# Two one-hot matrices per group of tokens: both by one equality each, the gate multiplied in by another engine

## The chip, the cores and the metric

The kernel runs on one core of one Trainium2 chip. The time is that of the device for one execution, in microseconds; less is better. TensorE (PE) multiplies matrices, VectorE (DVE) and ScalarE (ACT) work on tiles in the on-chip memory SBUF and on TensorE's results in PSUM, GpSimd (POOL) works on SBUF and issues indirect DMAs, SyncE (SP) issues the other DMAs. Engines run side by side and meet at semaphores.

## The reference

Two layers of an encoder for 512 tokens of width 1024. Each layer is a mixer (8 differential attention heads, 8 neighbourhood heads), a layer norm, the PEER feed-forward and a layer norm. The change is in PEER: every token has 8 heads with 16 chosen experts of 16384 each, 128 picks in all, an expert being a pair of keys (e1, e2) out of 128 x 128.

```python
    e1 = jnp.take_along_axis(i1, ci // PEER_TOPK, axis=-1)
    e2 = jnp.take_along_axis(i2, ci % PEER_TOPK, axis=-1)
    idx = e1 * PEER_N_KEYS + e2
    g = jax.nn.softmax(sc, axis=-1)
...
        u = u_tab[ic]
        h = jax.nn.gelu(jnp.einsum('chkd,cd->chk', u, xc).astype(jnp.float32), approximate=False)
        w = (gc * h).astype(x.dtype)
        return jnp.einsum('chk,chkd->cd', w, v_tab[ic])
```

## The kernel before, in words

The first 384 tokens (TD) are computed densely: hidden values of all 16384 experts by matrix products, times a dense table of gates that is zero at the experts that a token didn't choose. The last 128 tokens go another way ("tail"): for each of their 128 picks the row of `peer_u` is gathered by an indirect DMA, one row per partition, and multiplied into x and summed (`dot`, L165); later the rows of `peer_v` are gathered and added.

A layer has the stages project, attend, route, gates and experts, each a block that all engines enter and leave together. `route` leaves, per dense token, the first key, the second key and the gate of its 128 picks in a column: `key1T`, `key2T`, `gateT`, each 128 picks x 384 tokens. `gates` makes the dense table from them. For a token, matrix A (picks x 128) has the gate in the column of the first key, matrix B (picks x 128) has a one in the column of the second key, and A transposed times B is the token's 128 x 128 table of gates. The work goes in units of four tokens (GT = 4); eight units (GU = 8) are a turn; four turns (TPI = 4) are one of three iterations. So a layer has 96 units in 12 turns. The first iteration is written out, the others are a loop.

What each engine does in a turn of `gates`:

- DVE, per unit: four `tensor_scalar` (L1123), one per token, which compare iota with the token's first keys and multiply by the gate in the same instruction, then one `tensor_tensor` equality for B of all four tokens (L1126). Behind unit 4 it makes the low part of the next weight group (`split_u`, L1115). Behind units 0, 2 and, in all but the first iteration, 4 it takes one `dot` (L165) of the tail. With two buffers of A and of B, unit u waits until TensorE has done unit u - 2 (semaphore `g_prod`).
- PE, per unit: four products A, B into a bank (L1162, float32), then six matmuls of the hidden values of a further weight group (L218 to L220), 384 columns each.
- ACT: the high part of the next weight group, the copy of each bank to `gate_stage` (L1201), the Gelu of the hidden values.
- SP: loads of weight groups, stores of hidden values and, every second turn, 4 MB of gates.
- POOL: 36 gathers one behind the other (L155), four at once and each later one as soon as the `dot` four places earlier has freed its slot of the ring (`g_used`).

```python
def gather(nc, pool, a, tail, n):

    if n >= RING:
        pool.wait_ge(tail.used, n - RING + 1)
```

Of the kernel before, what the change touches and what calls it, by code (L numbers as in the profile page):

```python
# [28 lines left out]
ALU = mybir.AluOpType  # L29
# [3 lines left out]
P = 128  # L33
# [1018 lines left out]
def gates(nc, l, a, per, xh, xl, picks, stream, tail, stored, hid_out, gate_scratch, hidden_scratch, sem):  # L1052
# [9 lines left out]
    with ExitStack() as ctx:  # L1062
        m = Mem(nc, ctx)
        A = [m.sb(f"onehot1_{i}", [P, GT, NK]) for i in range(2)]
        B = [m.sb(f"onehot2_{i}", [P, GT, NK]) for i in range(2)]
# [7 lines left out]
        ab_done, g_done, g_moved = sem("g_ab"), sem("g_prod"), sem("g_moved")  # L1073
# [4 lines left out]


# [32 lines left out]
        def _(dve):  # L1112
# [5 lines left out]
            def onehots(i, k, u, free):  # L1118
                if free:
                    dve.wait_ge(g_done, i * (TPI * GU) + (k * GU + u - 1))  # L1120
                for t in range(GT):
                    col = i * (TPI * GU * GT) + ((k * GU + u) * GT + t)
                    nc.vector.tensor_scalar(A[u % 2][:, t, :], iota[:, :], key1[:, bass.ds(col, 1)],  # L1123
                                            gate[:, bass.ds(col, 1)], ALU.is_equal, ALU.mult)
                col = i * (TPI * GU * GT) + (k * GU + u) * GT
                nc.vector.tensor_tensor(B[u % 2][:, :, :], iota[:, None, :].to_broadcast([P, GT, NK]),  # L1126
                                        key2[:, bass.ds(col, GT)][:, :, None].to_broadcast([P, GT, NK]),
                                        ALU.is_equal).then_inc(ab_done, 1)

            xt = per["x"][:, TG, :]  # L1130
            first_dots = U_IN_GATES - (ITERS - 1) * U_A_TURN

            def body(i, first):
# [4 lines left out]
                for k in range(TPI):  # L1138
                    for u in range(GU):
                        onehots(i, k, u, not first or k * GU + u >= 2)  # L1140
                        if u == GU // 2:
                            split_u(i, k + 1)
                        if u % 2 == 0 and u // 2 < a_step:
                            dot(nc, dve, tail, xt, base, k * a_step + u // 2)
# [4 lines left out]
        def _(pool):  # L1149
            for n in range(U_IN_GATES + RING):  # L1150
                gather(nc, pool, a, tail, n)

        @block.tensor
        def _(pe):
            def body(i, first):
                for k in range(TPI):
                    for u in range(GU):
                        pe.wait_ge(ab_done, i * (TPI * GU) + (k * GU + u + 1))
                        if not first or k * GU + u >= 4:
                            pe.wait_ge(g_moved, i * (TPI * GU) + (k * GU + u - 3))  # L1160
                        for t in range(GT):
                            ins = nc.tensor.matmul(bank[u % 4][:, t * NK:(t + 1) * NK], A[u % 2][:, t, :],  # L1162
                                                   B[u % 2][:, t, :], start=True, stop=True)
# [444 lines left out]
```

## Time and profile before

| | |
|---|---|
| median of 3 runs | 3771.78 us (3770.36 to 3776.98) |
| the profiled execution | 3764.4 us, its span 3762.6 us |
| PE busy, DVE busy, ACT busy, POOL busy | 89%, 70%, 33%, 23% of the span |
| mean granted TensorE clock | 0.961 of full speed |
| stage gates, first layer | from 822.8 us to about 1067 us |
| stage gates, second layer | from 2655.8 us to about 2899 us |

A profile shows one execution. Busy time is the time in which an engine runs an instruction. In a timeline a row is an instruction, or a few merged ones (x4), with its start and its duration in us; an instruction may be recorded as started while the one before it drains, so the distance from start to start tells the cadence. In a row, "out<-in" are the tiles written and read; in brackets stand the idle time before it and what ended it. PEclk is the granted TensorE clock as a share of 2.4 GHz.

### The profile page before, as it was taken

The page shows a single profiled execution, that of the slowest core. Times are in us where ns is not written, and L with a number is a line of the kernel's source. Part 1 is how long each engine was busy: PE and PEld are TensorE (multiplying, and loading weights), DVE is VectorE, ACT ScalarE, POOL GpSimd, SP SyncE. Part 2 cuts the span into 40 slices and gives each one's busy share as a digit, 9 for nine tenths or more (in the row PEclk, how much of TensorE's full clock was granted, in tenths as well). Part 3 has the DMA queues.
Part 4 walks back from the last instruction along what each step waited for, and adds up shares of the span by engine and source line. Part 5 has one row for each costly group of instructions (what it writes and reads, how often), then busy time and mean ns, then how long its engine had stood idle before and what let it go on. Part 6 is the DMA issues. An engine that isn't in the chain of part 4 may idle for free. (4 is left out here: it accounts for less than half of the span.)

```text
span 3762.6 us, 49492 instructions
## 1 busy us (share of the span) xinstructions
PE 3357.6 (89%) x17238; PEld 2900.1 (77%) x17238; DVE 2630.6 (70%) x5218; ACT 1224.2 (33%) x1704; POOL 859.5 (23%) x616
## 2 busy tenths in 40 slices
PE   0889979878889999999969988898888999999996
PEld 0775558878889999988847655788888899999885
DVE  0245549989968876768843454699897878766786
ACT  0224433223333333333322344322333333333332
POOL 0021000001125544433311110000111444444332
PEclk9999989989999999999989999999999999999998
DMA  4730012446689988879945100234567989888895
GB/s 67 209 105 1 1 47 78 139 142 234 251 319 344 358 313 277 275 242 352 352 136 130 57 1 1 83 112 140 196 232 274 353 327 355 304 276 263 294 353 193
DMA packets 325330, 769.65 MB, mean 205 GB/s; under 512 B 48662, under 2 KB 203798, under 8 KB 290870
## 3 DMA queue, kind: packets, MB, share of 16 engines
q1 hardware_dynamic: 251446, 499.26, 39.5%
q0 software_dynamic: 73728, 268.47, 19.9%
q8 instruction: 78, 1.28, 0.1%
q14 instruction: 78, 0.64, 0.1%
HBM read 689.02 MB, written 86.51 MB: 206 GB/s over the span
## 5 line engine op out<-in xcount | busy, mean ns | idle before, releaser
L155 POOL DMA_INDIRECT g_ring<-in_peer_u,g_idx x256 | 329.9, 1289 | 1302.6 <-DVE g_ring L165 688.9
L218 PE MATMUL o_bank<-v_hi,w_hi 128*128 128x512 f32 x1536 | 599.3, 390 | 11.9 <-DVE w_lo L1395 11.9
L220 PE MATMUL o_bank<-v_hi,w_lo 128*128 128x512 f32 x1536 | 600.1, 391 | 0.0
L219 PE MATMUL o_bank<-v_lo,w_hi 128*128 128x512 f32 x1536 | 600.0, 391 | 0.0
L155 POOL DMA_INDIRECT g_ring<-in_peer_v,g_idx x256 | 400.6, 1565 | 650.6 <-DVE x_sb L173 600.7
L1380 DVE TENSOR_TENSOR v_lo<-v_raw,v_hi 128x2048 fp32r<-128x2048 f32 x128 | 293.1, 2290 | 211.0 <-ACT v_hi L1321 210.9
L218 PE MATMUL h_bank<-x_hi,ws_hi 128*128 128x384 f32 x1152 | 386.9, 336 | 4.5 <-PEq L1062 4.5
L220 PE MATMUL h_bank<-x_hi,ws_lo 128*128 128x384 f32 x1152 | 387.2, 336 | 0.0
L219 PE MATMUL h_bank<-x_lo,ws_hi 128*128 128x384 f32 x1152 | 386.6, 336 | 0.0
L165 DVE SCALAR_TENSOR_TENSOR g_ring<-g_ring,x_sb 128x1024 f32<-128x1024 f32 x256 | 307.9, 1221 | 91.7 <-DMA g_ring<-in_peer_u,g_idx 90.9
L1321 ACT CAST v_hi<-v_raw 128x2048 fp32r<-128x2048 f32 x128 | 244.8, 1912 | 346.2 <-PE o_bank L220 331.5
L218 PEld LDWEIGHTS o_bank<-v_hi,w_hi 128*128 128x128 f32 x1536 | 289.3, 188 | 71.1 <-issue 12.5
L173 DVE SCALAR_TENSOR_TENSOR x_sb<-g_ring,g_h,x_sb 128x1024 f32<-128x1024 f32 x256 | 328.2, 1282 | 20.4 <-DVE x_sb L173 13.3
L218 PE MATMUL r_bank<-x_hi,ws_hi 128*128 128x384 f32 (+1 forms) x768 | 283.9, 370 | 60.9 <-DVE ws_lo L906 48.0
L220 PEld LDWEIGHTS o_bank<-v_hi,w_lo 128*128 128x128 f32 x1536 | 289.1, 188 | 60.6
L219 PEld LDWEIGHTS o_bank<-v_lo,w_hi 128*128 128x128 f32 x1536 | 289.3, 188 | 58.6
L1162 PE MATMUL g_bank<-onehot 128*128 128x128 f32 x1536 | 226.1, 294 | 68.7 <-DVE onehot L1126 68.4
L1162 PEld LDWEIGHTS g_bank<-onehot 128*128 128x128 f32 x1536 | 212.1, 206 | 87.1 <-DVE onehot L1126 84.8
L219 PE MATMUL r_bank<-x_lo,ws_hi 128*128 128x384 f32 (+1 forms) x768 | 278.6, 363 | 0.0
L220 PE MATMUL r_bank<-x_hi,ws_lo 128*128 128x384 f32 (+1 forms) x768 | 278.6, 363 | 0.0
L1123 DVE TENSOR_SCALAR onehot<-iota,key1T,gateT 128x128 f32<-128x128 f32 x768 | 227.2, 356 | 30.9 <-PE g_bank L1162 24.5
L218 PEld LDWEIGHTS h_bank<-x_hi,ws_hi 128*128 128x128 f32 x1152 | 217.4, 189 | 7.7 <-issue 5.1
(179 smaller groups left out, 6192.3 us busy)
## 6 DMA issues: line engine op xcount, KB each, us to landing
ws_raw<-in_uT SPq DMA_DIRECT2D x128, 1024.0 KB, 7.0
v_raw<-in_peer_v SPq DMA_DIRECT2D x128, 1024.0 KB, 7.2
gates_T<-gate_stage SPq DMA_DIRECT2D x12, 4096.0 KB, 15.0
g_raw<-gates_T SPq DMA_DIRECT2D x128, 384.0 KB, 8.9
w_raw<-in_w_in SPq DMA_DIRECT2D x24, 1024.0 KB, 6.0
ws_raw<-hidden_T SPq DMA_DIRECT2D x56, 384.0 KB, 5.0
ws_raw<-in_peer_wq SPq DMA_DIRECT2D x16, 1024.0 KB, 5.5
hidden_T<-r_hid SPq DMA_DIRECT2D x32, 384.0 KB, 5.8
```

The source lines that it names most:

```text
L155: nc.gpsimd.indirect_dma_start(out=tail.ring[n % RING][:, :], out_offset=None, in_=table.rearrange("l e d -> (l e) d"), in_offset=bass.Ind ...
L165: nc.vector.scalar_tensor_tensor(row, row, 1.0, xt, ALU.mult, ALU.mult, accum_out=tail.h[:, bass.ds(base + j, 1)]).then_inc(tail.used, 1)
L173: nc.vector.scalar_tensor_tensor(xt, tail.ring[j % RING][:, :], tail.h[:, bass.ds(base + j, 1)], xt, ALU.mult, ALU.add).then_inc(tail.used, 1)
L218: nc.tensor.matmul(out, lh, rh, start=start, stop=False)
L219: nc.tensor.matmul(out, lh, rl, start=False, stop=False)
L220: return nc.tensor.matmul(out, ll, rh, start=False, stop=stop)
L1123: nc.vector.tensor_scalar(A[u % 2][:, t, :], iota[:, :], key1[:, bass.ds(col, 1)], gate[:, bass.ds(col, 1)], ALU.is_equal, ALU.mult)
L1162: ins = nc.tensor.matmul(bank[u % 4][:, t * NK:(t + 1) * NK], A[u % 2][:, t, :], B[u % 2][:, t, :], start=True, stop=True)
L1321: nc.scalar.copy(v_hi[k][:, :, :], v_raw[k][:, :, :]).then_inc(v_split, 1)
L1380: nc.vector.tensor_tensor(v_lo[k][:, :, :], v_raw[k][:, :, :], v_hi[k][:, :, :].bitcast(F32), ALU.subtract).then_inc(v_ready, 1)
```

## The change

A and B are both made by one equality of DVE over the unit's four tokens; the gate is no longer in A then. POOL multiplies it into A, in place (L1159 of the changed kernel), once DVE has finished the unit, and TensorE waits for POOL (semaphore `g_gated`) instead of DVE. POOL's gathers stand between these products, in an order written out for the whole stage. A and B have four buffers each, so DVE's unit u waits for TensorE's unit u - 4.

```diff
-        A = [m.sb(f"onehot1_{i}", [P, GT, NK]) for i in range(2)]
-        B = [m.sb(f"onehot2_{i}", [P, GT, NK]) for i in range(2)]
+        AB = 4
+        A = [m.sb(f"onehot1_{i}", [P, GT, NK]) for i in range(AB)]
+        B = [m.sb(f"onehot2_{i}", [P, GT, NK]) for i in range(AB)]
...
             def onehots(i, k, u, free):
                 if free:
-                    dve.wait_ge(g_done, i * (TPI * GU) + (k * GU + u - 1))
-                for t in range(GT):
-                    col = i * (TPI * GU * GT) + ((k * GU + u) * GT + t)
-                    nc.vector.tensor_scalar(A[u % 2][:, t, :], iota[:, :], key1[:, bass.ds(col, 1)],
-                                            gate[:, bass.ds(col, 1)], ALU.is_equal, ALU.mult)
+                    dve.wait_ge(g_done, i * (TPI * GU) + (k * GU + u - AB + 1))
                 col = i * (TPI * GU * GT) + (k * GU + u) * GT
-                nc.vector.tensor_tensor(B[u % 2][:, :, :], iota[:, None, :].to_broadcast([P, GT, NK]),
+                nc.vector.tensor_tensor(A[u % AB][:, :, :], iota[:, None, :].to_broadcast([P, GT, NK]),
+                                        key1[:, bass.ds(col, GT)][:, :, None].to_broadcast([P, GT, NK]),
+                                        ALU.is_equal)
+                nc.vector.tensor_tensor(B[u % AB][:, :, :], iota[:, None, :].to_broadcast([P, GT, NK]),
                                         key2[:, bass.ds(col, GT)][:, :, None].to_broadcast([P, GT, NK]),
                                         ALU.is_equal).then_inc(ab_done, 1)
...
         @block.gpsimd
         def _(pool):
-            for n in range(U_IN_GATES + RING):
+            for n in range(RING):
                 gather(nc, pool, a, tail, n)
+            n = RING
+            for i in range(ITERS):
+                a_step = (first_dots if i == 0 else U_A_TURN) // TPI
+                for q in range(TPI * GU):
+                    at_unit = i * (TPI * GU) + q
+                    pool.wait_ge(ab_done, at_unit + 1)
+                    nc.gpsimd.tensor_tensor(A[at_unit % AB][:, :, :], A[at_unit % AB][:, :, :],
+                                            gate[:, at_unit * GT:(at_unit + 1) * GT][:, :, None]
+                                            .to_broadcast([P, GT, NK]), ALU.mult).then_inc(gated, 1)
+                    u = q % GU - 1
+                    if u >= 0 and u % 2 == 0 and u // 2 < a_step:
+                        gather(nc, pool, a, tail, n)
+                        n += 1
+            assert n == U_IN_GATES + RING
...
         @block.tensor
...
-                        pe.wait_ge(ab_done, i * (TPI * GU) + (k * GU + u + 1))
+                        pe.wait_ge(gated, i * (TPI * GU) + (k * GU + u + 1))
...
-                            ins = nc.tensor.matmul(bank[u % 4][:, t * NK:(t + 1) * NK], A[u % 2][:, t, :],
-                                                   B[u % 2][:, t, :], start=True, stop=True)
+                            ins = nc.tensor.matmul(bank[u % 4][:, t * NK:(t + 1) * NK], A[u % AB][:, t, :],
+                                                   B[u % AB][:, t, :], start=True, stop=True)
```

The order on DVE, before, in units 1 to 4 of a turn of the first iteration (`onehot_0` and `onehot_1` are the buffers of A where key1T is read, of B where key2T is read):

```order
L1123 TENSOR_SCALAR onehot_1<-iota,key1T,gateT 128x128 [waits g_prod]
L1123 TENSOR_SCALAR onehot_1<-iota,key1T,gateT 128x128 x3
L1126 TENSOR_TENSOR onehot_1<-iota,key2T 128x512
L1123 TENSOR_SCALAR onehot_0<-iota,key1T,gateT 128x128 [waits g_prod]
L1123 TENSOR_SCALAR onehot_0<-iota,key1T,gateT 128x128 x3
L1126 TENSOR_TENSOR onehot_0<-iota,key2T 128x512
L165 SCALAR_TENSOR_TENSOR g_ring,g_h<-g_ring,x_sb 128x1024 [waits g_landed3]
```

and the same place now, up to the split:

```order
L1125 TENSOR_TENSOR onehot_1<-iota,key1T 128x512 [waits g_prod]
L1128 TENSOR_TENSOR onehot_1<-iota,key2T 128x512
L1125 TENSOR_TENSOR onehot_2<-iota,key1T 128x512 [waits g_prod]
L1128 TENSOR_TENSOR onehot_2<-iota,key2T 128x512
L165 SCALAR_TENSOR_TENSOR g_ring,g_h<-g_ring,x_sb 128x1024 [waits g_landed3]
L1125 TENSOR_TENSOR onehot_3<-iota,key1T 128x512 [waits g_prod]
L1128 TENSOR_TENSOR onehot_3<-iota,key2T 128x512
L1125 TENSOR_TENSOR onehot_0<-iota,key1T 128x512 [waits g_prod]
L1128 TENSOR_TENSOR onehot_0<-iota,key2T 128x512
L1118 TENSOR_TENSOR ws_lo<-ws_raw,ws_hi 128x2048 [waits ws_hi_done]
```

Five instructions of a unit became two; dots and splits keep their places between the units.

The order on POOL, before, in the whole stage and at the start of the next:

```order
L155 DMA g_ring<-in_peer_u,g_idx 128x1024 x4
L155 DMA g_ring<-in_peer_u,g_idx 128x1024 [waits g_used] x32
L1062 UNCONDITIONAL_BRANCH
L1469 UNCONDITIONAL_BRANCH [waits barrier_Pool_Activation_PE_DVE_SP_gather]
L155 DMA g_ring<-in_peer_u,g_idx 128x1024 [waits g_used] x92
```

and now, in the first units of the stage:

```order
L155 DMA g_ring<-in_peer_u,g_idx 128x1024 x4
L1159 TENSOR_TENSOR onehot_0<-onehot_0,gateT 128x512 [waits g_ab]
L1159 TENSOR_TENSOR onehot_1<-onehot_1,gateT 128x512 [waits g_ab]
L155 DMA g_ring<-in_peer_u,g_idx 128x1024 [waits g_used]
L1159 TENSOR_TENSOR onehot_2<-onehot_2,gateT 128x512 [waits g_ab]
L1159 TENSOR_TENSOR onehot_3<-onehot_3,gateT 128x512 [waits g_ab]
L155 DMA g_ring<-in_peer_u,g_idx 128x1024 [waits g_used]
```

Each gather now stands behind the product of the unit that follows its dot; before, a gather waited for its slot alone.

## Rows read from the trace of the kernel before

**Rows 1.** The page's first part: busy time, share, instructions of each engine.
```profile
PE 3357.6 (89%) x17238; PEld 2900.1 (77%) x17238; DVE 2630.6 (70%) x5218; ACT 1224.2 (33%) x1704; POOL 859.5 (23%) x616
```
**Rows 2.** Windows (span, busy and count, PEclk, DMA share, GB/s) of turns in gates.
```profile
850.33:867.89 17.56, 16.02 (x115) 15.38 (x114) 17.56 (x46) 7.27 (x12) 1.87 (x2) 1.00 0.41 142
944.04:964.48 20.44, 17.74 (x115) 17.00 (x114) 18.79 (x48) 7.28 (x12) 2.81 (x4) 0.92 0.89 353
```
**Rows 3.** Timeline of DVE in a three-dot turn (start us, us, instruction).
```profile
945.33 1.11 DVE L1123 TENSOR_SCALAR onehot<-iota,key1T,gateT 128x128 f32<-128x128 f32 x4
946.36 0.68 DVE L1126 TENSOR_TENSOR onehot<-iota,key2T 128x512 f32<-128x512 f32 x1
946.96 1.22 DVE L165 SCALAR_TENSOR_TENSOR g_ring<-g_ring,x_sb 128x1024 f32<-128x1024 f32 x1
...
948.10 1.33 DVE L1123 TENSOR_SCALAR onehot<-iota,key1T,gateT 128x128 f32<-128x128 f32 x4
...
951.37 2.28 DVE L1115 TENSOR_TENSOR ws_lo<-ws_raw,ws_hi 128x2048 fp32r<-128x2048 f32 x1
```
**Rows 4.** Waits from 899 to 1063 us (us in total, times, longest).
```profile
DVE onehot L1123 <- PE g_bank L1162: 11.8, 7, 1.9
```
**Rows 5.** Timeline of PE, first L218 of four units; window of the first.
```profile
957.40 0.51 PE L218 MATMUL gh_bank<-x_hi,ws_hi 128*128 128x384 f32 x1
...
960.88 0.48 PE L218 MATMUL gh_bank<-x_hi,ws_hi 128*128 128x384 f32 x1
...
962.90 0.42 PE L218 MATMUL gh_bank<-x_hi,ws_hi 128*128 128x384 f32 x1
...
964.83 0.42 PE L218 MATMUL gh_bank<-x_hi,ws_hi 128*128 128x384 f32 x1
...
957.40:960.80 3.40, 3.40 (x16) 3.40 (x15) 2.29 (x7) 0.59 (x1) 0.00 (x0) 0.53 0.85 352
```
**Rows 6.** Products and additions of POOL by line (duration ns min/median/max).
```profile
L553 POOL TENSOR_TENSOR q_diff_rows<-dqT,row_quarters x32: 1038/1040/1560, 262.9 to 2240.8; 128x512 f32<-128x512 f32 x32
L553 POOL TENSOR_TENSOR q_na_rows<-nqT,row_halves x32: 602/612/617, 266.9 to 2269.1; 128x256 f32<-128x256 f32 x32
...
L1480 POOL TENSOR_TENSOR x_sb<-x_sb,ln_params x6: 2346/2366/3312, 1902.0 to 3742.0; 128x1024 f32<-128x1024 f32 x6
```
**Rows 7.** Timelines of DVE and POOL at the last layer norm.
```profile
3741.86 1.28 DVE L265 SCALAR_TENSOR_TENSOR x_sb<-x_sb,bn_mv,ln_params 128x1024 f32<-128x1024 f32 x1
3743.17 3.24 DVE L268 SCALAR_TENSOR_TENSOR x_sb<-x_sb,ln_rs,ln_params 128x1024 f32<-128x1024 f32 x1
...
3742.02 3.31 POOL L1480 TENSOR_TENSOR x_sb<-x_sb,ln_params 128x1024 f32<-128x1024 f32 x1 [0.94 <-DVE x_sb L1454]
```
**Rows 8.** Timelines in attend, where POOL's product meets a DVE operation.
```profile
390.74 0.75 DVE L641 SCALAR_TENSOR_TENSOR probs<-probs,map_factor 128x512 f32<-128x512 f32 x1
...
390.83 1.56 POOL L553 TENSOR_TENSOR q_diff_rows<-dqT,row_quarters 128x512 f32<-128x512 f32 x1 [9.18 <-PE S L712]
```
**Rows 9.** Timelines in attend, where a DVE operation meets POOL's product.
```profile
362.22 0.61 POOL L553 TENSOR_TENSOR q_na_rows<-nqT,row_halves 128x256 f32<-128x256 f32 x1
...
362.29 1.09 DVE L673 TENSOR_TENSOR heads_out<-heads_out,heads_ms 128x512 f32<-128x512 f32 x1 [0.51 <-POOL heads_ms L566]
```
**Rows 10.** Timelines in experts: a gather and two operations of DVE.
```profile
1109.85 2.28 DVE L1375 TENSOR_TENSOR ws_lo<-ws_raw,ws_hi 128x2048 fp32r<-128x2048 f32 x1
1112.05 2.28 DVE L1380 TENSOR_TENSOR v_lo<-v_raw,v_hi 128x2048 fp32r<-128x2048 f32 x1
...
1105.83 0.94 POOL L155 DMA_INDIRECT g_ring<-in_peer_u,g_idx  x1 [1.07 <-DVE g_ring L165]
...
1110.20 2.75 POOL L155 DMA_INDIRECT g_ring<-in_peer_u,g_idx  x1 [0.60 <-DVE g_ring L165]
```
**Rows 11.** DMA issues from 822 to 1070 us (median us to landing).
```profile
g_ring<-in_peer_u,g_idx POOLq DMA_INDIRECT x36, 6.7
```
**Rows 12.** Timeline of DVE at the start of gates.
```profile
829.95 1.23 DVE L165 SCALAR_TENSOR_TENSOR g_ring<-g_ring,x_sb 128x1024 f32<-128x1024 f32 x1 [5.43 <-DMA g_ring<-in_peer_u,g_idx]
```

More of the change, by code:

```diff
@@ L1072, in gates @@
         hb = [m.bank(f"gh_bank{i}") for i in range(EG)]
-        ab_done, g_done, g_moved = sem("g_ab"), sem("g_prod"), sem("g_moved")
+        ab_done, gated, g_done, g_moved = sem("g_ab"), sem("g_gated"), sem("g_prod"), sem("g_moved")
         u_in, u_split, u_ready = stream.loaded, stream.hi_done, stream.lo_done
@@ L1076, in gates @@
         block = ctx.enter_context(nc.Block("gates"))
+        first_dots = U_IN_GATES - (ITERS - 1) * U_A_TURN
         def iterations(eng, body):
@@ L1130, in _ @@
             xt = per["x"][:, TG, :]
-            first_dots = U_IN_GATES - (ITERS - 1) * U_A_TURN
             def body(i, first):
@@ L1139, in body @@
                     for u in range(GU):
-                        onehots(i, k, u, not first or k * GU + u >= 2)
+                        onehots(i, k, u, not first or k * GU + u >= AB)
                         if u == GU // 2:
```

## The prediction

> **What bounds the kernel now.** The page's first part comes first [rows 1]: TensorE is busy 89% of the span and VectorE (DVE) 70%, averages over stages with different limits. All that the change touches lies in the stage "gates", which runs once per layer; so I read that stage by turns (eight units of four tokens, with one weight group split beside them).
>
> There are 12 turns per layer. In the first iteration's four turns DVE takes two gathered rows each ("dots"), in the other eight turns three. By the windows [rows 2] a two-dot turn lasts 17.56 us with DVE busy for all of it, and a three-dot turn 20.44 us with DVE busy 18.79. The DVE timeline [rows 3] gives the cadence, start to start: four tensor_scalars of a unit 1.03 us (945.33 to 946.36), the equality of the second one-hot 0.60 (946.36 to 946.96), a dot 1.14 (to 948.10), and the split 2.20 (its 2.28 less the 0.08 by which each of these operations overlaps the next). Eight units at 1.63 and the split make 15.24, with two dots 17.52: that is the 17.56 seen, so **DVE alone sets a two-dot turn**. With three dots it is 18.66, and 1.78 us of the 20.44 are left over: waits for TensorE to free one of two buffers. The waits agree [rows 4]: 11.8 us in eight turns. TensorE runs a unit in 1.93 to 2.02 us (first L218 at 960.88, 962.90 and 964.83), 15.5 us a turn; behind a gap its granted clock falls to the lower of its two levels, 1.2 GHz, and a unit takes 3.48 us (957.40 to 960.88) [rows 5]. That gap is in front of unit 5, where DVE has just done the split and a dot.
>
> **What the change does to DVE.** The four tensor_scalars (1.03 us) become one equality over 128x512, the same form as that of the second one-hot, so I take its 0.60. That is 0.43 us less per unit; 192 units (96 a layer) make 82.6 us less work on the engine that bounds the stage. Four buffers instead of two let DVE lead TensorE by three units, some 5.8 us of TensorE's time, more than the split and a dot (3.34 us); so I take the 1.78 us of waits in the 16 three-dot turns as gone, 28.5 us.
>
> **What it puts on POOL.** 192 multiplications of 128x512 float32, each between DVE and TensorE in the chain. The nearest row is POOL's product with a column spread over the inner dimension, the very form of this one, 1040 ns [rows 6]. The upper bound is the in-place addition of two full operands over 128x1024, 2366 ns; from 256 to 512 elements the first form grows from 612 to 1040 ns, which leaves 0.18 us fixed, so 512 elements at the dense rate cost 0.18 + 2.18/2 = 1.27 us. I take 1.04. Per turn POOL has 8.3 us of products and three gathers of 0.94 [rows 10]: it would fit under any turn **if the two engines ran side by side**.
>
> They do not. At 3741.86 DVE runs an operation with two operands in SBUF; POOL's addition, issued at 3742.02, takes 3.31 us instead of 2.37, and ends 2.33 us after DVE's 1.14 us of cadence were over (3743.00); DVE's next such operation, recorded from 3743.17, lasts 3.24 us and ends 1.08 us behind POOL [rows 7]. Each excludes the other. The same in the form that counts: POOL's 128x512 product at 390.83 takes 1.56 us instead of 1.04 because DVE's probs operation runs from 390.74 to 391.49 [rows 8], and at 362.29 DVE's product with a spread column lasts 1.09 us, not 0.68 as a product-sized operation does alone [rows 3], since POOL's product runs until 362.83 [rows 9]. In this stage **every DVE instruction of the changed loop has two SBUF operands**: both equalities, the dots and the split. So POOL's products are added to DVE's time, not laid under it.
>
> The price of one product to DVE: POOL starts about 0.14 us ahead of the recorded end of DVE's operation (391.49 - 0.14 + 1.04 = 392.39), and DVE's next ends 0.55 us after POOL (363.38 against 362.83). Against an undisturbed successor, which ends 0.61 us after its predecessor (0.60 cadence), the next one ends at -0.14 + 1.04 + 0.55 = 1.45 us, so 0.84 later; I use **0.83**. With the upper duration of 1.27 it is 1.06. From below: if one product in five finds DVE idle behind a slow TensorE unit, its mean is 0.66.
>
> The Trainium skill has a rule against this change: "SBUF — State Buffer", section "Who interferes with whom", says that a VectorE instruction with two SBUF inputs and a GpSimd instruction that reads SBUF shut each other out for the whole instruction. By the whole 1.04 us instead of the 0.83 that the rows leave, the sum would be 40 us higher; the rows decide. On the size of the product, "GPSIMD Engine Reference", section "Elementwise — side-by-side cycle accounting", gives about 2.6 cycles per element at 1.2 GHz for two inputs, an estimate of 1.11 us for 512 elements before dispatch; by it the sum would be some 13 us higher than by the row.
>
> **Does POOL get its turn?** DVE has its next instruction queued when POOL asks. The gather at 1110.20 is such a case: DVE runs two splits back to back (1109.85 and 1112.05), the gather takes 2.75 us instead of 0.94 [rows 10], so it waited 1.81 us, to 1112.01, and passed ahead of the second split. So I let them alternate. Gathers did not delay DVE there (the second split still takes 2.28), so the gathers themselves add nothing, wherever they are put. Each is now queued behind a product that waits for DVE's signal, so it goes out a unit or so later than before (up to some 5 us). The dot that needs the row comes four dots on, more than a turn, and a gather lands in 6.7 us [rows 11]: hidden. At the stage's start POOL issues four gathers ahead of the first product; DVE waits for the first row until 829.95 anyhow [rows 12], so TensorE's later first unit costs at most the one product already counted.
>
> **The sum.** Per three-dot turn: 8 x (0.60 + 0.60 + 0.83) + 3 x 1.14 + 2.20 = 21.86 us against 20.44, +1.42; 16 of them +22.7. Per two-dot turn: 16.24 + 2.28 + 2.20 = 20.72 against 17.56, +3.16; 8 of them +25.3. Together **+48 us**. Checked the other way: -82.6 - 28.5 + 192 x 0.83 = +48.3. TensorE, at 15.5 us of work in 21.9, will show the lower level more often behind unit 4; a unit then takes 3.48 against DVE's 2.03, and three buffered units carry that. The profiled execution took 3764.4 us (span 3762.6), 7.4 below the median of 3771.8; on that median the forecast is 3820, on the profiled execution 3812.
>
> **Rivals.**
> *A, the change works (faster).* The equalities read iota and the keys with zero strides; if such operands do not exclude POOL, nothing is added. DVE then needs 15.2 us and TensorE 15.5 per turn: 16 x 4.9 + 8 x 2.06 = 95 us less, 3676 us. It decides wherever the price per product is below 0.58 us (111 / 192). For it: no row pairs a zero-stride equality with a POOL product. Against it: the operation at 362.29 has one spread operand, and POOL's own product with two spread operands still blocked it. DMA is busy 0.89 of the turn shown, which carries a store of gates [rows 2]: 18.2 us of transfers that would have to spread into the lighter turn behind it. Chance 0.12.
> *B, dearer product (slower).* In-place reading of a full operand runs at the dense rate, 1.06 per product: 192 x 0.23 = 44 us more, 3864 us. For it: L1480 is in place. Against: the inner spread of the second operand is what L553 has. Chance 0.17.
> *C, POOL is kept out (slower).* DVE's queued instruction wins each time, POOL gets in only when DVE stops at a buffer, and the chain product, TensorE, buffer becomes serial: up to 1.20 + 1.04 + 1.0 (TensorE's product) = 3.24 us per unit, 31.5 us per three-dot and 30.4 per two-dot turn: up to 280 us more, 4050, and out of the range at half of that. Against it stands the gather of rows 10. Chance 0.05.
> *D, the terms cancel.* Part of the products slip into DVE's idle time and the price comes near 0.6. Chance 0.06.
>
> **How the numbers follow.** The forecast (0.83, give or take 0.05, and a baseline that moves by some 7 us between runs) has 0.60. About 0.2% (7.5 us) is what this measurement can tell from no change. Faster takes A and a little of D, 0.13; same the rest of D, 0.05; slower 0.82. The range leaves out A and C, the rest of its edge goes to the bounds: 0.66 per product (-33 us) gives 3787, 1.06 plus the spread of the runs gives 3872. So 3785 to 3872.
>
> **What would show it.** In the changed profile: the first one-hot's equality near 680 ns when alone, but the two equalities with means well over that (a good half of them stretched by about 0.8); POOL products of 1.04 us alone and 1.5 to 3 us when they meet a dot or the split; three-dot turns of about 21.9 and two-dot turns of 20.7; waits of DVE for TensorE near nothing; no product's work hidden. I am wrong if turns are near 15.6 (A), if undisturbed products take 1.27 (B), or if DVE stands at its buffer waits (C).

## The result, and the profile after

The changed kernel takes 3829.9 us (median of 4 runs, 3824.3 to 3835.1) against 3772.3 us before (4 runs, 3770.4 to 3777.0): **57.6 us slower**, a ratio of 1.0151 with a 95% interval of 1.0133 to 1.0168. The forecast was 3820. The profiled execution is the slowest of the four, 3835.1 us with a span of 3832.9, some 5 above its median; the time is therefore compared by turns of the stage gates, not by spans.

The page's first part, to be laid beside [rows 1], and by line POOL's new product and the equality for B:

```profile
PE 3366.9 (88%) x17238; PEld 2871.1 (75%) x17238; DVE 2712.4 (71%) x4642; ACT 1226.8 (32%) x1704; POOL 1171.0 (31%) x808
```
```profile
L1159 POOL TENSOR_TENSOR onehot<-onehot,gateT 128x512 f32<-128x512 f32 x192 | 290.4, 1513 | 144.5 <-DVE onehot L1128 143.3
L1128 DVE TENSOR_TENSOR onehot<-iota,key2T 128x512 f32<-128x512 f32 x192 | 236.9, 1234 | 0.0
```

DVE has 576 instructions fewer, and is busy 82 us longer. The same equality that takes 0.68 us alone [rows 3] now has a mean of 1.23. The windows of a two-dot turn and of a three-dot turn, to be laid beside [rows 2]:

```profile
862.88:883.75 20.87, 17.35 (x113) 15.11 (x114) 20.87 (x22) 7.27 (x12) 14.96 (x10) 1.00 0.35 121
992.95:1015.39 22.44, 17.48 (x114) 15.04 (x113) 22.44 (x24) 7.25 (x12) 15.83 (x11) 1.00 0.41 135
```

The two-dot turn went from 17.56 to 20.87 us, the three-dot turn from 20.44 to 22.44, and DVE is busy for the whole of both. 8 x 3.31 + 16 x 2.00 = 58.5 us: the turns of gates account for the 57.6 us.

The timelines of DVE and POOL in the second of these turns show how. DVE, from the second equality of unit 4 to that of unit 7:

```profile
999.48 1.52 DVE L1128 TENSOR_TENSOR onehot<-iota,key2T 128x512 f32<-128x512 f32 x1
1000.92 2.28 DVE L1118 TENSOR_TENSOR ws_lo<-ws_raw,ws_hi 128x2048 fp32r<-128x2048 f32 x1
1003.12 2.05 DVE L165 SCALAR_TENSOR_TENSOR g_ring<-g_ring,x_sb 128x1024 f32<-128x1024 f32 x1
...
1006.31 0.68 DVE L1125 TENSOR_TENSOR onehot<-iota,key1T 128x512 f32<-128x512 f32 x1
1006.92 1.52 DVE L1128 TENSOR_TENSOR onehot<-iota,key2T 128x512 f32<-128x512 f32 x1
1008.36 0.68 DVE L1125 TENSOR_TENSOR onehot<-iota,key1T 128x512 f32<-128x512 f32 x1
1008.96 1.96 DVE L1128 TENSOR_TENSOR onehot<-iota,key2T 128x512 f32<-128x512 f32 x1
```

and POOL beside it:

```profile
1001.87 2.23 POOL L1159 TENSOR_TENSOR onehot<-onehot,gateT 128x512 f32<-128x512 f32 x1
1006.48 1.42 POOL L1159 TENSOR_TENSOR onehot<-onehot,gateT 128x512 f32<-128x512 f32 x1 [2.38 <-DVE onehot L1128]
1008.04 1.25 POOL L155 DMA_INDIRECT g_ring<-in_peer_u,g_idx  x1 [0.15 <-issue]
1009.31 1.05 POOL L1159 TENSOR_TENSOR onehot<-onehot,gateT 128x512 f32<-128x512 f32 x1
```

The product of 1006.48 belongs to unit 5 and is issued while the first equality of unit 6 still runs (from 1006.31). It waits 0.38 us, works its 1.04 and ends at 1007.90; the second equality, recorded from 1006.92, does not end before 1008.44 and so takes 1.52 us instead of 0.68. This repeats in nearly every unit. From the first equality of one unit to that of the next (1006.31 to 1008.36) it is 2.05 us: two cadences of 0.60 and **0.845 us for the product**. Beside the split it is the same: the product of 1001.87 stands until 1004.10, and the dot behind the split takes 2.05 us instead of 1.22.

One row does not fit: the equality of 1008.96, in unit 7 of every three-dot turn, takes 1.96 us. The product beside it (1009.31) stands on POOL behind the turn's third gather (1008.04), and is recorded with 1.05 us, as if it had waited for nothing.

### The profile page after: what moved, and what is told of

Read it like the earlier page. It is cut to its first block and busy times, and to the rows that moved or that the text cites. A ratio compares the mean times of both kernels' runs of the same rounds, so it can differ in the third digit from the quotient of the medians.

```text
span 3832.9 us, 48724 instructions
## 1 busy us (share of the span) xinstructions
PE 3366.9 (88%) x17238; PEld 2871.1 (75%) x17238; DVE 2712.4 (71%) x4642; ACT 1226.8 (32%) x1704; POOL 1171.0 (31%) x808
## 5 line engine op out<-in xcount | busy, mean ns | idle before, releaser
L155 POOL DMA_INDIRECT g_ring<-in_peer_u,g_idx x256 | 350.8, 1370 | 899.7 <-issue 619.3
L218 PE MATMUL o_bank<-v_hi,w_hi 128*128 128x512 f32 x1536 | 599.7, 390 | 12.3 <-DVE w_lo L1410 12.3
L218 PE MATMUL h_bank<-x_hi,ws_hi 128*128 128x384 f32 x1152 | 387.2, 336 | 4.5 <-PEq L1062 4.5
L165 DVE SCALAR_TENSOR_TENSOR g_ring<-g_ring,x_sb 128x1024 f32<-128x1024 f32 x256 | 321.9, 1276 | 80.3 <-DMA g_ring<-in_peer_u,g_idx 79.9
L218 PEld LDWEIGHTS o_bank<-v_hi,w_hi 128*128 128x128 f32 x1536 | 289.6, 189 | 71.6 <-issue 12.9
L173 DVE SCALAR_TENSOR_TENSOR x_sb<-g_ring,g_h,x_sb 128x1024 f32<-128x1024 f32 x256 | 328.0, 1281 | 19.2 <-DVE x_sb L173 13.6
L218 PE MATMUL r_bank<-x_hi,ws_hi 128*128 128x384 f32 (+1 forms) x768 | 284.2, 370 | 60.6 <-DVE ws_lo L906 47.2
L1159 POOL TENSOR_TENSOR onehot<-onehot,gateT 128x512 f32<-128x512 f32 x192 | 290.4, 1513 | 144.5 <-DVE onehot L1128 143.3
L1177 PEld LDWEIGHTS g_bank<-onehot 128*128 128x128 f32 x1536 | 187.7, 192 | 179.8 <-POOL onehot L1159 170.7
L1128 DVE TENSOR_TENSOR onehot<-iota,key2T 128x512 f32<-128x512 f32 x192 | 236.9, 1234 | 0.0
```

Source lines behind the costliest of these rows:

```text
L155: nc.gpsimd.indirect_dma_start(out=tail.ring[n % RING][:, :], out_offset=None, in_=table.rearrange("l e d -> (l e) d"), in_offset=bass.Ind ...
L165: nc.vector.scalar_tensor_tensor(row, row, 1.0, xt, ALU.mult, ALU.mult, accum_out=tail.h[:, bass.ds(base + j, 1)]).then_inc(tail.used, 1)
L173: nc.vector.scalar_tensor_tensor(xt, tail.ring[j % RING][:, :], tail.h[:, bass.ds(base + j, 1)], xt, ALU.mult, ALU.add).then_inc(tail.used, 1)
L218: nc.tensor.matmul(out, lh, rh, start=start, stop=False)
L1128: nc.vector.tensor_tensor(B[u % AB][:, :, :], iota[:, None, :].to_broadcast([P, GT, NK]), key2[:, bass.ds(col, GT)][:, :, None].to_broadca ...
L1159: nc.gpsimd.tensor_tensor(A[at_unit % AB][:, :, :], A[at_unit % AB][:, :, :], gate[:, at_unit * GT:(at_unit + 1) * GT][:, :, None] .to_bro ...
```

## The experiments

All edits are to the changed kernel unless the text says otherwise. Kernels that ran on one chip share their runs of before: no product, four buffers, iota in PSUM and ScalarE's gate 3770.6 us (median of 7); the memset, half the product and the moved gather 3764.9 (a single run of before and of each of the three, so that they are read by their turns); the three follow-ups 3770.2 (7); the control 3769.3 (13).

### The product taken out

```diff
-            for n in range(RING):
+            for n in range(U_IN_GATES + RING):
                 gather(nc, pool, a, tail, n)
...
-                    nc.gpsimd.tensor_tensor(A[at_unit % AB][:, :, :], A[at_unit % AB][:, :, :],
-                                            gate[:, at_unit * GT:(at_unit + 1) * GT][:, :, None]
-                                            .to_broadcast([P, GT, NK]), ALU.mult).then_inc(gated, 1)
...
-                        pe.wait_ge(gated, i * (TPI * GU) + (k * GU + u + 1))
+                        pe.wait_ge(ab_done, i * (TPI * GU) + (k * GU + u + 1))
```

> POOL's multiplication is left out, so the gates are not in the table; TensorE waits for DVE again and POOL's gathers run free. Everything else is as in the change (one equality for each one-hot, four buffers). Theory (the products shut DVE out, 0.84 us each): DVE needs 9.6 + 3.42 + 2.2 = 15.2 us in a three-dot turn and TensorE 15.5, so turns fall from 22.4 and 20.9 to about 15.6 and 15.6, 16 x 6.8 + 8 x 5.3 = 151 us less than the change: about 3680. Rival (the equality with zero strides is itself slower in the loop, or the extra hand-over is what costs): turns stay above 18 us and the time above 3730.

Measured: 3687.2 us (3686.3 to 3692.6), ratio to before 0.9784 [0.9768, 0.9801]. Two-dot turns take 15.47 us, measured from one store of hidden values to the next, as the four three-dot turns here:

```profile
894.29:909.90 15.61, 15.61 (x116) 15.61 (x115) 15.61 (x24) 7.24 (x11) 3.44 (x3) 1.00 0.99 389
909.90:926.93 17.03, 15.73 (x115) 15.41 (x113) 14.17 (x23) 7.24 (x12) 3.44 (x3) 1.00 0.65 239
926.93:942.39 15.46, 15.46 (x115) 15.46 (x114) 15.46 (x24) 7.11 (x11) 3.44 (x3) 1.00 0.99 396
942.39:960.14 17.75, 15.83 (x115) 15.38 (x114) 15.18 (x24) 7.13 (x12) 3.44 (x3) 1.00 0.62 234
```

Without the product the change is worth -83 us; the product turns that into +58, so it costs 141 us. TensorE is now what fills the turn (15.5 us). Every second three-dot turn is longer, and the waits say why (us in total, times, longest); they are two links of one chain.

```profile
ACT ws_hi L1186 <- DMA ws_raw<-in_uT: 16.3, 4, 4.5
DVE ws_lo L1118 <- ACT ws_hi L1186: 9.6, 4, 2.9
```

The weight group arrives late, behind the 4 MB store of gates with which it shares the DMA engines (busy share 0.99). Where the product's cost is worked out from turns, that slack has to be counted: DVE's work without it is 14.08 us in a two-dot turn and 15.22 in a three-dot turn, the turns are 15.47 and on average 16.46. So 8 x 1.39 + 16 x 1.24 = 31 us of the added DVE time fall into slack: 192 x 0.845 = 162, plus 16 x 0.44 = 7 for the long equality, less 31, makes 138 against the 141 measured.

### Four buffers alone, in the kernel before

```diff
-        A = [m.sb(f"onehot1_{i}", [P, GT, NK]) for i in range(2)]
-        B = [m.sb(f"onehot2_{i}", [P, GT, NK]) for i in range(2)]
+        AB = 4
+        A = [m.sb(f"onehot1_{i}", [P, GT, NK]) for i in range(AB)]
+        B = [m.sb(f"onehot2_{i}", [P, GT, NK]) for i in range(AB)]
...
-                    dve.wait_ge(g_done, i * (TPI * GU) + (k * GU + u - 1))
+                    dve.wait_ge(g_done, i * (TPI * GU) + (k * GU + u - AB + 1))
```

> The kernel before with nothing changed but four buffers of each one-hot. Theory (the 1.78 us left over in a three-dot turn are waits that two buffers cause): three-dot turns fall from 20.44 to 18.66, two-dot turns stay at 17.56, 28 us less than before: 3744. Rival (the waits come from TensorE's clock, which falls in the gap behind unit 4, and stay): within 5 us of before.

Measured: 3741.9 us (3739.3 to 3750.8), 0.9933 [0.9916, 0.9949], which is 28.8 us less; the prediction took 28.5 for this part. Three-dot turns are 18.70 us from split to split (930.68, 949.38, 968.08), against DVE's bare work of 18.66. The rival, TensorE's clock, is out: in two of the three turns from 930.68 to 986.77 the granted clock is still 0.91, and they are no longer than the one at 1.00.

### The equalities' iota in PSUM, the product kept

```diff
+        iota_ps = m.bank("iota_bank")
...
-                nc.vector.tensor_tensor(B[u % AB][:, :, :], iota[:, None, :].to_broadcast([P, GT, NK]),
+                nc.vector.tensor_tensor(B[u % AB][:, :, :], iota_ps[:, None, 0:NK].to_broadcast([P, GT, NK]),
...
+            nc.vector.tensor_copy(iota_ps[:, 0:NK], iota[:, :]).then_inc(iota_put, 1)
```

(and A's equality likewise.) This tells "the two engines exclude each other where both read SBUF through a second operand" from "a product on POOL simply costs DVE time": the work is all still there.

> The change with a copy of iota in a free PSUM bank, which both equalities read instead of the one in SBUF, so that each has a single operand in SBUF. Theory (it is DVE's second SBUF operand that excludes POOL's product): equalities stay near 0.68 us and are no longer stretched, only dots and splits still meet products; turns of 15.6 to 17 us, time 3680 to 3710. Rival (any DVE work excludes POOL, or the serial chain over POOL costs): turns stay above 20 us and the time above 3810.

Measured: 3713.6 us (3708.6 to 3716.2), 0.9845 [0.9829, 0.9862], 4 us above the range that was expected. By line (ns min/median/max), this kernel and then the changed one:

```profile
L1130 DVE TENSOR_TENSOR onehot<-iota_bank,key2T x192: 672/676/687, 827.8 to 2841.9; 128x512 f32<-128x512 f32 x192
L1163 POOL TENSOR_TENSOR onehot<-onehot,gateT x192: 1031/1043/2025, 834.6 to 2843.4; 128x512 f32<-128x512 f32 x192
L1120 DVE TENSOR_TENSOR ws_lo<-ws_raw,ws_hi x24: 2291/2748/3815, 842.6 to 2835.1; 128x2048 fp32r<-128x2048 f32 x24
```
```profile
L1128 DVE TENSOR_TENSOR onehot<-iota,key2T x192: 675/1522/1960, 832.6 to 2961.5; 128x512 f32<-128x512 f32 x192
L1159 POOL TENSOR_TENSOR onehot<-onehot,gateT x192: 1038/1422/2232, 839.6 to 2963.5; 128x512 f32<-128x512 f32 x192
```

With one operand in PSUM not one equality is stretched, neither B's above nor A's (693 ns at most), and most products take their bare 1.04 us. The exclusion is gone where the operand moved, and stays where it did not: the split still reads two SBUF tiles, and so does the dot.

```profile
986.78 2.88 DVE L165 SCALAR_TENSOR_TENSOR g_ring<-g_ring,x_sb 128x1024 f32<-128x1024 f32 x1
```
```profile
984.54 0.98 POOL L155 DMA_INDIRECT g_ring<-in_peer_u,g_idx  x1
985.54 3.03 POOL L1163 TENSOR_TENSOR onehot<-onehot,gateT 128x512 f32<-128x512 f32 x3
```

Three products, queued up behind a gather, run in one row; the dot that is due meanwhile waits for all of them. With 1.67 us for that dot and 0.47 for the split on top of DVE's 15.2, most three-dot turns come to 17.35 us, where at most 17 was expected. The late weight group takes a part too: two turns of the first layer, from the splits of 873.13 and 906.56, last 19.37 us, and DVE waits 3.69 and 1.93 us for it there. The Trainium skill, "SBUF — State Buffer", section "Who interferes with whom", has this rule: a VectorE instruction with at most one SBUF input, outside the 2-port modes (`tensor_tensor` has none), does not contend with GpSimd. The trace agrees (687 and 693 ns at most in the two equalities).

### POOL only writes

The product replaced by a memset of a scratch tile, 128x640, so the one-hots stay without their gate. Each memset waits for the one before it.

```diff
+        idle = m.sb("pool_scratch", [P, 5 * NK])
...
-                    nc.gpsimd.tensor_tensor(A[at_unit % AB][:, :, :], A[at_unit % AB][:, :, :],
-                                            gate[:, at_unit * GT:(at_unit + 1) * GT][:, :, None]
-                                            .to_broadcast([P, GT, NK]), ALU.mult).then_inc(gated, 1)
+                    if at_unit:
+                        pool.wait_ge(gated, at_unit)
+                    nc.gpsimd.memset(idle[:, :], 0.0).then_inc(gated, 1)
```

> POOL's multiplication is replaced by a memset of a scratch tile of 128x640, so the gates are not in the table. The chain DVE, POOL, TensorE and POOL's queue stay; POOL reads nothing from SBUF in it. The memset should take 0.62 us (0.204 us for 128 elements and 0.108 for 8 in the setup). Theory (DVE is shut out by POOL's reading): DVE is not stretched, turns near 15.6 us. Rival 1 (any POOL instruction that touches SBUF shuts DVE out): each unit is stretched by some 0.5 us, three-dot turns of about 19.3 us. Rival 2 (the hand-over over POOL costs): turns well above 15.6 without a stretched DVE instruction, and DVE waits for buffers.

Measured: 3708.7 us (one run; before 3764.9). The equalities of DVE stay unstretched beside 192 memsets of 633 ns:

```profile
L1129 DVE TENSOR_TENSOR onehot<-iota,key2T x192: 677/685/741, 825.7 to 2836.0; 128x512 f32<-128x512 f32 x192
```

So it is POOL's reading of SBUF against DVE's second SBUF operand, not POOL's work as such.

The turns of about 15.6 us that were expected are only half there. From one store of hidden values to the next, every second three-dot turn takes 18.5 to 21.3 us, where the kernel without the product has 16.2 to 19.2, and DVE waits up to 5.3 us for ScalarE's part of the late weight group. Against its own before the run gains 56 us, not 83. Why the weight group costs more beside the memsets stays open; it is no stretching, and DVE's waits for buffers are 1.8 us in the whole execution.

### Half the product

POOL multiplies two tokens of each unit's four; the other two stay without their gate.

```diff
-                    nc.gpsimd.tensor_tensor(A[at_unit % AB][:, :, :], A[at_unit % AB][:, :, :],
-                                            gate[:, at_unit * GT:(at_unit + 1) * GT][:, :, None]
-                                            .to_broadcast([P, GT, NK]), ALU.mult).then_inc(gated, 1)
+                    nc.gpsimd.tensor_tensor(A[at_unit % AB][:, 0:2, :], A[at_unit % AB][:, 0:2, :],
+                                            gate[:, at_unit * GT:at_unit * GT + 2][:, :, None]
+                                            .to_broadcast([P, 2, NK]), ALU.mult).then_inc(gated, 1)
```

> POOL multiplies the gate into two of a unit's four tokens only, so the table is wrong for the other two; all else as in the change. The product over 256 elements takes 0.61 us (attend). Theory (the stretch follows the length of the product): 0.61 - 0.20 = 0.41 us per unit instead of 0.84, so a three-dot turn takes 22.44 - 8 x 0.43 = 19.0 us and a two-dot turn 17.4. Rival (a fixed price per hand-over): turns stay above 21 us.

Measured: 3753.2 us (one run). Three-dot turns 19.03 us, two-dot turns 17.45. A product of 0.61 us stretches an equality from 0.68 to 1.10, by 0.42; one of 1.04 us by 0.845. At both sizes the price lies 0.2 us below POOL's own duration. In unit 7 again one equality is longer than the rest (1.53, DVE's and then POOL's timeline):

```profile
1013.69 1.53 DVE L1128 TENSOR_TENSOR onehot<-iota,key2T 128x512 f32<-128x512 f32 x1
```
```profile
1012.77 1.25 POOL L155 DMA_INDIRECT g_ring<-in_peer_u,g_idx  x1
1014.04 0.63 POOL L1159 TENSOR_TENSOR onehot<-onehot,gateT 128x256 f32<-128x256 f32 x1
```

By +0.43 over 1.10, the same as the +0.44 of the whole product. It does not scale with the product, which points at the gather.

### The third gather moved under the split

```diff
-                    u = q % GU - 1
-                    if u >= 0 and u % 2 == 0 and u // 2 < a_step:
+                    late = i > 1 or (i == 1 and q >= GU)
+                    for _ in range({1: 1, 3: 2 if late else 1}.get(q % GU, 0)):
                         gather(nc, pool, a, tail, n)
                         n += 1
+            gather(nc, pool, a, tail, n)
+            n += 1
```

> The change with POOL's third gather of each three-dot turn moved from behind unit 5's product to behind unit 3's product of the next turn, where DVE runs the split. Theory (a product queued behind a running gather takes hold of the shared access before the gather has ended, which stretched one equality per three-dot turn by a further 0.44 us, the one at 1008.96 that took 1.96 us instead of 1.52): three-dot turns of 22.0 us instead of 22.44. Rival (that stretch belongs to unit 7 for another reason): still 22.44.

Measured: 3821.2 us (one run). From split to split, six three-dot turns of 22.00 us (945.83 to 1077.81, 131.98 / 6) against 22.44 in the changed kernel (956.04 to 1068.24, 112.20 / 5): just the 0.44. The long equality is gone; the longest in a turn is 1.52:

```profile
1019.86 1.52 DVE L1128 TENSOR_TENSOR onehot<-iota,key2T 128x512 f32<-128x512 f32 x1
```

So the 0.44 us come with the place of the third gather. But a gather ahead of a product is not enough. In the changed kernel every turn has two more products that stand queued behind a gather, and those cost DVE no more than the rest. The first of them, POOL's rows and DVE's:

```profile
995.37 1.25 POOL L155 DMA_INDIRECT g_ring<-in_peer_u,g_idx  x1 [0.15 <-issue]
996.64 1.16 POOL L1159 TENSOR_TENSOR onehot<-onehot,gateT 128x512 f32<-128x512 f32 x1
```
```profile
996.83 1.52 DVE L1125 TENSOR_TENSOR onehot<-iota,key1T 128x512 f32<-128x512 f32 x1
```

There a dot (995.69, 1.21 us) still runs on DVE when the gather is over at 996.62; beside the second gather (1000.60 to 1001.85) it is the split. Beside the third, the equality of 1008.36 is over at 1009.04 and the gather only at 1009.29. Nor does a gather do it alone: without the product the gathers lie beside equalities too, and none of those takes more than 699 ns. So the rows show the extra where DVE's running instruction ends before the gather does and a product stands behind that gather. Why is only argued: the product seems to claim the read path once it is at the head of POOL's queue, while the gather in front is still at work, and DVE's next instruction then waits for both. No run looks inside that.

### ScalarE multiplies the gate in

```diff
+            def scale_a(n):
...
+                act.wait_ge(ab_done, n + 1)
+                for t in range(GT):
+                    ins = nc.scalar.activation(A[n % AB][:, t, :], A[n % AB][:, t, :], ACT.Copy,
+                                               scale=gate[:, n * GT + t:n * GT + t + 1])
+                ins.then_inc(gated, 1)
```

ScalarE multiplies the gate into A of unit u + 2 just ahead of its copy of the bank of unit u. POOL keeps its gathers alone.

> The change with the gate multiplied in by ScalarE, four copies with the gate as their scale per unit, two units ahead of TensorE, instead of by POOL; gathers run free on POOL. Theory (the exclusion is DVE's and POOL's alone): DVE is never stretched; ScalarE has 7.3 us of other work in a turn and 8 x 0.65 to 8 x 1.1 of these, so TensorE with 15.5 bounds the turn: about 3680 to 3690. Rival (a third engine in the chain costs by its hand-overs): turns above 18 us, above 3730.

Measured: 3731.4 us (3729.6 to 3733.0), 0.9896 [0.988, 0.9913]: faster than before, but 40 to 50 us short of what was expected. From one store of hidden values to the next, turns take 15.75 to 15.9 us or, nearly every second one, 19.2 to 22.4. The first of the long ones in each layer is a two-dot turn (19.9 and 19.7). The waits from 850 to 1040 us:

```profile
DVE ws_lo L1119 <- ACT ws_hi L1187: 21.6, 7, 5.1
PEld g_bank L1164 <- ACT onehot L1200: 21.3, 7, 5.1
...
ACT ws_hi L1187 <- DMA ws_raw<-in_uT: 18.7, 5, 4.7
```

The late weight group again, but here it stands in ScalarE's in-order queue with the gate products behind it: while ScalarE waits for the load, TensorE waits for gates.

### Three follow-ups: the load earlier, and the gather moved

The edit to the load: SP issues the load of each weight group one turn earlier, ahead of the stores of that turn.

```diff
+            load(0, 2)
...
-                    load(i, k + 2)
+                    if i * TPI + k < ITERS * TPI - 1:
+                        load(i, k + 3)
...
-            iterations(sp, body)
+            for i in range(ITERS):
+                body(i, i == 0)
```

With ScalarE's products:

> The run act_gate (ScalarE multiplies the gate in), and the load of a weight group issued one turn earlier. Theory (act_gate missed its 3680 to 3690 because ScalarE, waiting in order for the late weight load, held back the gate products behind it and so TensorE and DVE): store turns fall from 19 to 22 us to 15.8 to 16.5, total about 3685 to 3695 us. Rival (ScalarE is full, or the DMA engines are): store turns stay above 18, total 3715 to 3731.

Measured: **3683.2 us** (3666.9 to 3685.4), 0.9756 [0.9727, 0.9784], just below the range that was expected and the fastest of all the kernels that compute the whole result. In the first layer ten steps from split to split in a row take 15.76 us each (one of them 15.77), so no turn is longer than the others. The window of one turn, and ScalarE's timeline at its start:

```profile
910.33:926.09 15.76, 15.76 (x115) 15.49 (x115) 15.42 (x23) 15.76 (x45) 3.44 (x3) 1.00 0.70 249
```
```profile
908.27 2.02 ACT L1191 CAST ws_hi<-ws_raw 128x2048 fp32r<-128x2048 f32 x1
910.06 1.41 ACT L1204 ACTIVATE onehot<-onehot,gateT 128x128 f32<-128x128 f32 x4
911.25 0.70 ACT L1217 COPY gate_stage<-g_bank 128x512 f32<-128x512 f32 x1
911.71 1.42 ACT L1204 ACTIVATE onehot<-onehot,gateT 128x128 f32<-128x128 f32 x4
```

ScalarE is now the bound, with TensorE (15.5) and DVE (15.2) just under it: by start to start, four products take 1.19 and the copy 0.46, eight units 13.2, the cast 1.79 and two Gelus of 0.39 make 15.77. On these small operations, "ScalarE: Activation LUTs", section "What ACT_TABLE_LOAD costs", of the Trainium skill gives 186 ns + 0.833 ns per element, 93 ns more for a per-partition scale, and an overlap of 93 ns. An estimate from it is 386 ns alone and 293 apart; the trace agrees, with 384 ns as the shortest of 768 and 1.19 / 4 = 298 apart.

The control, the kernel before with the earlier load alone:

> The kernel before, and only the load of a weight group issued one turn earlier: the control to act_gate_load. My theory (before is bound by DVE in every turn of the gates stage, 17.56 and about 20.4 us of work, and the late load hides behind that; act_gate_load's gain of 87 us is from the equalities and the early load has its 48 us only once DVE is no longer the bound): turns stay at 17.5 and about 20.4 us, total 3770, within 0.2%. Rival (the early load by itself takes a wait out of before too): three-dot turns come down by 1 us or more and the total by 24 us or more, to below 3750.

Measured: 3767.0 us (10 runs) against 3769.3 (13 runs), 0.9995 [0.9984, 1.0005]. Between five splits of three-dot turns three steps are 20.44 us and one 21.30 (before: 20.42 to 20.67), so nothing is gained there. The early load is worth nothing while DVE is the bound, and 48 us once ScalarE carries the gates.

With iota in PSUM, first the gather moved, then the load too:

> The run iota_in_psum, and the third gather of a three-dot turn issued under the split, not behind the products. My theory (only a product that reads SBUF while an equality reads two SBUF tiles shuts the two out of each other; with iota in PSUM what is left of the stretching is the dot and the split, which read two SBUF tiles, and they meet three queued products only because the gather held POOL): the dot at a turn's start comes down from 2.9 to about 2.1 us, three-dot turns from 17.4 to 16.4 on average, total 3713.6 - 8 x 3 x 0.8 to 1.0 = about 3690 to 3700 us. Rival (the store turns are bound by the late weight group, as in the run without the product): they stay at 17.0 to 17.7 and the total at 3710 to 3715.

> The run psum_gather, and the load of a weight group issued one turn earlier, ahead of the hidden and gate stores. Theory (the transfer is only queued behind the 4 MB store and then holds up ScalarE's high half and DVE's low half): ScalarE's wait for the weight load goes away and three-dot turns are all alike at about 15.8 to 16.4 us; total about 3685 to 3695 us. Rival (the DMA engines themselves are full in these turns, busy share 0.99 in the run without the product): the store moves behind the load and its own buffers run late, the turns stay at 17 or more, total 3705 to 3715.

Measured: 3718.1 us (3711.0 to 3724.5), 0.9853 [0.9836, 0.987], and 3712.0 us (3707.8 to 3720.0), 0.9839 [0.9823, 0.9856]. Both theories of mine missed: neither is faster than the kernel with iota in PSUM alone (3713.6) beyond the spread. Waits of the first from 890 to 1026 us, and below them those of the second:

```profile
...
POOL onehot L1163 <- DVE onehot L1130: 27.7, 37, 5.3
ACT ws_hi L1206 <- DMA ws_raw<-in_uT: 15.0, 5, 3.6
PEld g_bank L1183 <- POOL onehot L1163: 12.5, 7, 3.0
...
DVE g_ring L165 <- DMA g_ring<-in_peer_u,g_idx: 10.4, 5, 4.0
```
```profile
...
PEld g_bank L1187 <- POOL onehot L1167: 13.7, 8, 3.6
PE g_bank L1187 <- POOL onehot L1167: 11.1, 7, 3.2
DVE g_ring L165 <- DMA g_ring<-in_peer_u,g_idx: 8.2, 3, 5.3
```

The dot at the turn's start did come down in most turns of the first (2.88 to 1.22 us), and the earlier load did take away ScalarE's wait (15.0 us to none). But a gather under the split is itself held up by it:

```profile
958.38 2.29 DVE L1120 TENSOR_TENSOR ws_lo<-ws_raw,ws_hi 128x2048 fp32r<-128x2048 f32 x1 [1.04 <-ACT ws_hi L1206]
```
```profile
958.70 2.78 POOL L155 DMA_INDIRECT g_ring<-in_peer_u,g_idx  x1 [0.30 <-issue]
```

It ends at 961.48, 0.8 us behind the split. The products queue up behind it, TensorE waits for POOL, and DVE, which no longer fills its turn, now waits for rows that land late (up to 5.3 us). In the changed kernel the same move did no harm; its turns of 22 us leave time for it. The later gather and the later landing are read from these waits; no run separates them. The second run's rival (the DMA engines themselves are full, 3705 to 3715) is not out either: the total lies in its range, and the turns are uneven, 15.1 to 23.2 us. In the longest, from the split of 936.90, a store of gates is under way and the DMA engines are busy 0.80 of it, while DVE waits 5.33 us for one row.

## Why the prediction was right, and where it was not

- **DVE as the bound, exclusion as the mechanism**: right. Iota in PSUM (no equality stretched) and the memset (none either) show that it is two SBUF operands of DVE against a POOL instruction that reads SBUF.
- **The price per product**: 0.83 forecast from [rows 8, 9]; 0.845 measured, with the product at 1.04 to 1.05 us as [rows 6] had it. The rule of the Trainium skill weighed there, a block for the whole instruction, is borne out in kind; in size each product costs 0.2 us less than its duration.
- **The two-dot turn**: 20.72 forecast, 20.87 measured (8 x 0.015 is most of it).
- **The three-dot turn**: 21.86 forecast, 22.44 measured. The step that failed is "the gathers themselves add nothing, wherever they are put". [rows 10] show a gather held up by DVE, with no product queued behind it. With a product queued behind the third gather, which outlasts the equality beside it, DVE pays 0.44 us per three-dot turn, 7 us in all; with 0.12 to 0.15 in each turn for the price per product, that is the 10 us by which the forecast was low. The forecast also put all three gathers of a turn at nothing; for two of them that held.
- **The waits for buffers, 28.5 us**: right, 28.8 by four buffers alone. **POOL gets its turn between two queued instructions of DVE**: right; each unit has one stretched operation, mostly B's equality (median 1.52) and not A's (0.68), since POOL asks when A's has begun.
- **Rival A** (no exclusion, 3676) is out by the stretched rows. Its size was about that of the change without the product, which took 3687; the late weight group, noted there as 18.2 us of transfers, cost 1.0 us per three-dot turn. **B** (dearer product) is out by the 1.04 us, **C** (POOL kept out) and **D** (terms that cancel) by the steady 2.05 us per unit: no product is kept waiting for long, and none slips into idle time of DVE.
- **TensorE's clock**: wrong on the side. I expected the lower level more often; the granted clock is 1.00 in the turns above and was 0.92 in the turn of [rows 2]. TensorE now stands idle twice around the split, 1.44 us (until 1004.15) and 1.59 us (until 1007.95), where before it was once, for 2.46 us (until 956.49). The four buffers are not what did it: with four buffers alone TensorE still stands idle for 2.46 us (until 973.21), and the clock is 0.91. As DVE sets the turn, this changed no time.

## What to carry to other kernels

Before work goes from DVE to POOL, look at the operands of both: where DVE's neighbours read two SBUF tiles and POOL reads SBUF, the move adds POOL's duration less some 0.2 us to DVE, for each instruction, however idle POOL looks on the page. Break it on either side: put a small constant operand of DVE in PSUM (here 116 us between 3829.9 and 3713.6), or give the work to ScalarE. And look at what comes next once the bound has fallen away. Here it was a transfer issued too late, which ScalarE's in-order queue turned into a wait of TensorE and DVE. Its earlier load was worth 48 us then, and nothing while DVE was the bound (3767.0 against 3769.3 us).

## What the runs showed of the chip that I had not expected

- A product queued on POOL behind a gather made DVE pay 0.43 to 0.44 us more where DVE's running instruction was over before the gather, whatever the product's own size (1.96 against 1.52, 1.53 against 1.10), and nothing more where a dot or the split still ran.
- A gather issued while a split runs waits it out (2.78 us where 0.98 is its own), although it only issues a DMA; one that starts 0.3 us ahead of the split does not (1.25 us at 1000.60). The Trainium skill, "SBUF — State Buffer", section "Who interferes with whom", reports a probe in which `tensor_tensor` did not stall a DMA, and marks its reason as inferred. Here the split is a `tensor_tensor`, and the gather stood until it was over: the trace decides for this form. The gather's indices lie in SBUF; whether it is held by reading them no run shows.
- A memset of POOL (633 ns for 128x640) runs beside DVE's two-operand equalities at no cost to them (741 ns at most).
